# A hybrid encoder block on eight cores: the first weight tile over both queues, the last gate's reciprocal in two turns, the embedding rows split later, and the last sums and transfers regrouped

## The chip, the cores and the metric

The program runs on all 8 cores of one Trainium2 chip. Each core computes its own 256 of the 2048 frames, and no core waits for another. The metric is the device time in microseconds of the slowest core. One set of runs of the kernel before gave 665.75, 666.14 and 669.01 us.

## The reference

One block of a streaming encoder works on `x` (2048 frames x 1024, float32), with residual sums between its parts:

```python
a = rmsnorm(h, g_mix);  z = a @ w_in
mq, mk = silu(causal_dwconv(z[..., q and k of group A], w_qk_conv))      # width 4
mh = head_layernorm(mlstm_chunkwise(mq, mk, mv, mi, mf)) * sigmoid(mo)   # 4 heads x 128
ah = chunk_band_attention(aq, ak, av, rel_bias)                          # 8 heads x 64, band of 576 keys
h = h + concat(mh, ah) @ w_out
h = h + (gelu(gate) * val) @ w_down        # gate, val = causal_dwconv(rmsnorm(h) @ w_up), width 3
h = h + (p @ w_ple) * sigmoid(rmsnorm(h) @ w_ple_gate)
y = rmsnorm(h)
```

`sigmoid(mo)` is the output gate of group A; `p` (256 per frame) is the extra embedding, and `y` is stored transposed, as 1024 rows of 256 frames for each core.

## The kernel before

A product of float32 accuracy is made of three matmuls in a rounded type (`three_products`, L77 to L79): each operand is split into an upper part, rounded by ScalarE (ACT), and a lower part, the difference, made by VectorE (DVE) or GpSimd (POOL). Weights come in panels of 1024 x 128. `Ring` loads a panel on SyncE's queue (SP), ACT rounds it (L150), POOL makes its lower part in two halves (L157), and TensorE (PE) waits for each half. ACT and POOL work 3 panels ahead (AHEAD).

The order of instructions on each engine is written out by hand, so an engine that waits holds up all that stands behind it. Three program parts follow each other:

`in_projection` projects all frames for the keys and values of group A, block by block, then the core's own columns. It opens with the first block: for each of 8 row tiles k, SP loads the tile of x (`load_x`, L373, into the room `all_early`) and a 128 x 512 tile of the key weights (`load_w`, L354, into `w_raw`). Only tile 0 of the weights goes over ACT's own DMA queue. ACT then rounds x (L721) and the weight (L734), DVE subtracts (L991, L996), PE multiplies (`first_step`, L447). The gate of the last head of group A leaves this part as a raw number in `last_gate`.

`attention` goes through n = 0 to 19: 4 pairs of heads c, with 5 turns m each (n = 5 c + m). In turn n DVE adds the bias to the scores of n + 1 (`add_bias`, a custom instruction at L1790), then comes `let_last_out(n)`, then `second_bank(n - 1)` (L1800), which copies half of the turned probabilities out of PSUM. PE's next turn (L1647) waits for that copy. `let_last_out` makes sigmoid(mo) of the last head as 1 / (1 + exp(-mo)): at n = 5 it adds 1, at n = 6 it takes the reciprocal (L1851, 128 x 258), at n = 7 it multiplies the head with it (L1854). While DVE does this, POOL makes the lower parts of the next pair's keys (`lower_keys`, L1510).

`rest_of_block` does the output projection, the FFN, the embedding and the last norm. The embedding rows `p` are rounded by ACT (L2087) ahead of the FFN's first panels, and POOL makes their lower part (L2255) after the panel UP + 5. In the last stage, output tile j ends on DVE with `embed_gate(j)`, `embed(j)` (L2182 to L2190) and, from j = 2, `add_last_square(j - 1)` (L2150), which adds the square of the tile before to a running sum. PE adds that sum over the partitions (L1996), then the square of the last tile (L1999); a root, a reciprocal and a spread (L2030) follow, and DVE scales two tiles of y at a time (L2247), after each of which SP stores them (L1960).

Of the kernel before, what the change touches and what calls it, by code (L numbers as in the profile page):

```python
# [19 lines left out]
P = 128  # L20
BANK = 512
# [194 lines left out]
def in_projection(nc, ring, consts, mixed, last_gate, pairs, early, early_hi, x_lo_room, v_room, z_room, xT, columns, w_in, zA, ident, ones, eps):  # L216
# [6 lines left out]
    with ExitStack() as ctx:  # L223
# [126 lines left out]
        def landed(sp, m):  # L350
            sp.wait_ge(stage_stored[m % 2], ((m - N_A) // 2 + 1) * 16)

        def load_w(queue, k, first):
            queue.dma_start(w_raw[:, k], w_in[k * P:(k + 1) * P, first:first + BANK]).then_inc(w_loaded[k], 16)  # L354

        def place(n, i):
            return FIRST_FILL[n] + i - FIRST_FILL[N_K]
# [9 lines left out]
        @block.sync  # L367
        def _(sp):
            def load_x(b, k):
                if b:  # L370
                    sp.wait_ge(x_split, (b - 1) * KD + k + 1)
                    sp.wait_ge(squared, (b - 1) * KD + k + 1)
                sp.dma_start(x_in[:, k], xT[k * P:(k + 1) * P, b * BANK:(b + 1) * BANK]).then_inc(x_loaded[k], 16)  # L373

            def load_v(k, g):
                sp.wait_ge(wv_rounded if g else wk_split, k + 1)
                first = 2 * M_WIDTH + 2 * g * P
                sp.dma_start(w_raw[:, k, 2 * g * P:2 * (g + 1) * P], w_in[k * P:(k + 1) * P, first:first + 2 * P]).then_inc(w_loaded[k], 16)

            for k in range(KD):  # L380
                load_x(0, k)
                if k:
                    load_w(sp, k, M_WIDTH)
                if k == 1:
                    sp.dma_start(consts.all[:, KD:], columns[:, KD:]).then_inc(constants_loaded, 16)
                if k >= 2:
                    load_v(k - 2, 0)
            load_v(KD - 2, 0)
            load_v(KD - 1, 0)
            for k in range(KD):  # L390
                load_v(k, 1)
            for b in range(1, BLOCKS):
                for k in range(KD):
                    load_x(b, k)
            sp.wait_ge(wv_split, 2 * KD)
            for n in range(RAW):
                ring.load(sp, n)
            for n in range(RAW, OUT):
                m = n - RAW - AHEAD
                if N_A <= m < N_V:  # L400
                    store(sp, m)
                ring.load(sp, n)
# [24 lines left out]
            landed(sp, N_V + 1)  # L427
            pairs.load_values(sp, 1)
            store(sp, N_V + 3)
            for n in range(OUT + 2, OUT + RAW):  # L430
                ring.load(sp, n)
            for s in range(2):
                sp.wait_ge(stage_stored[s], (N_O - N_A) // 2 * 16)
# [282 lines left out]
        def _(act):  # L716
# [13 lines left out]
                nc.scalar.activation(square[k % 2] if k else mean_sq, x_in[:, k], ACT.Square, scale=D ** -0.5).then_inc(squared, 1)  # L730

            def round_wk(k):
                act.wait_ge(w_loaded[k], 16)
                nc.scalar.activation(wk[0][:, k], w_raw[:, k], ACT.Copy).then_inc(wk_rounded, 1)  # L734

            def round_wv(k, g):
                act.wait_ge(w_loaded[k], 32 + 16 * g)
                nc.scalar.activation(wv[0][:, k, g, 0:2 * P], w_raw[:, k, 2 * g * P:2 * (g + 1) * P], ACT.Copy).then_inc(wv_rounded, 1)

            def roots_out(b):  # L740
# [104 lines left out]
                nc.scalar.activation(root, pX[:, 0:Q], ACT.Sqrt, bias=eps[:, 0:1]).then_inc(rooted, 1)  # L845

            nc.scalar.dma_start(consts.all[:, 0:KD], columns[:, 0:KD]).then_inc(x_loaded[0], 16)
            load_w(nc.scalar, 0, M_WIDTH)
            act.wait_ge(ident_made, 5)

            nc.scalar.activation(root_col[:, 0, 0:1], eps[:, 0:1], ACT.Square).then_inc(table_loaded, 1)
# [667 lines left out]
def attention(nc, ring, pairs, mixed, last_gate, gating, mix_hi, mix_lo, xT, h1, h1_loaded, ident):  # L1519
# [14 lines left out]
    with ExitStack() as ctx:  # L1534
# [188 lines left out]
        def _(act):  # L1723
# [28 lines left out]
            for n in range(ALL):  # L1752
                c, m = divmod(n, TURNS)
                exps(n)
                if n == GATE_AT:
                    nc.scalar.activation(last_gate[:], last_gate[:], ACT.Exp, scale=-1.0).then_inc(o_done, 1)
                if c == PAIRS - 2 and m == M_HEADS - 1:
                    act.wait_ge(gated, M_HEADS + 2)
                if n:
                    first_bank(n - 1)  # L1760
                if c + 1 < PAIRS and m == 0:
                    free_slot(c + 1)
                    pairs.round_queries(act, c + 1)
                if c + 1 < PAIRS and 0 < m <= 2:
                    pairs.round_keys(act, c + 1, m - 1)
                if c and m == 3:
                    heads_out(c - 1)
                if m == 3:

                    ring.round_up(act, OUT + c)  # L1770
                if c == PAIRS - 2 and m < M_HEADS:
                    nc.scalar.activation(mix_hi[:, m, :], mixed[:, m, :], ACT.Copy).then_inc(mix_rounded, 1)
# [4 lines left out]
        def _(dve):  # L1777
# [66 lines left out]
            def let_last_out(n):  # L1844

                if n == GATE_AT + 1:
                    dve.wait_ge(o_done, M_HEADS)
                    nc.vector.tensor_scalar(last_gate[:], last_gate[:], 1.0, None, ALU.add).then_inc(gated, 1)
                if n == GATE_AT + 2:
                    dve.wait_ge(gated, M_HEADS)  # L1850
                    nc.vector.reciprocal(last_gate[:], last_gate[:]).then_inc(gated, 1)  # L1851
                if n == GATE_AT + 3:
                    dve.wait_ge(gated, M_HEADS + 1)
                    nc.vector.tensor_tensor(mixed[:, M_HEADS - 1, :], mixed[:, M_HEADS - 1, :], last_gate[:], ALU.mult).then_inc(gated, 1)  # L1854

            nc.vector.memset(sums[:], 1.0)
# [45 lines left out]
def rest_of_block(nc, ring, consts, early, early_hi, begun, x_lo_room, x_room, v_room, mix_hi, mix_lo, h1, h1_loaded, pT, w_proj, ident, ones, eps, out):  # L1902

    FREE = 6
    LAST = 2
    with ExitStack() as ctx:  # L1906
        a = Pools(nc, ctx, "rest")
        x_hi = a.sb("x_hi", [P, KD, Q], fp32r)
# [42 lines left out]
        @block.sync  # L1951
        def _(sp):
            sp.dma_start(p_raw, pT.rearrange("(k p) t -> p k t", p=P)).then_inc(p_loaded, 16)
            sp.dma_start(proj_raw, w_proj.rearrange("(k p) n -> p k n", p=P)).then_inc(p_loaded, 16)
            for n in range(OUT + RAW + AHEAD, len(ring.panels)):
                ring.load(sp, n)
            for c in range(KD // LAST):
                sp.wait_ge(finished, c + 1)
                rows = out[c * LAST * P:(c + 1) * LAST * P, :].rearrange("(k p) t -> p k t", p=P)
                sp.dma_start(rows, y[:, c * LAST:(c + 1) * LAST, :]).then_inc(stored, 16)  # L1960
            sp.wait_ge(stored, KD // LAST * 16)

        @block.tensor
        def _(pe):
# [68 lines left out]
        def _(act):  # L2033
# [50 lines left out]
                    ring.round_up(act, OUT + j + AHEAD)  # L2084
                upper(j, 0)
            act.wait_ge(p_loaded, 32)
            nc.scalar.activation(p_hi, p_raw, ACT.Copy).then_inc(p_rounded, 1)  # L2087
            for j in range(KF):
                ring.round_up(act, UP + 2 * j + AHEAD)
                if j == 0:  # L2090
# [6 lines left out]
                gelu(j)  # L2097
                if 2 <= j < 2 + PROJ_PIECES:
                    nc.scalar.activation(piece_of(proj_hi, j - 2), piece_of(proj_raw, j - 2), ACT.Copy).then_inc(p_rounded, 1)
            round_act(KF - 1)  # L2100
            for j in range(KD):
                for i in range(D_PANELS):
# [16 lines left out]
        def _(dve):  # L2119
# [96 lines left out]
            lower_act(KF - 1)  # L2216
            for j in range(KD):
                if 1 <= j <= PROJ_PIECES:
                    dve.wait_ge(p_rounded, 1 + j)
                    nc.vector.tensor_tensor(piece_of(proj_lo, j - 1), piece_of(proj_raw, j - 1), f32(piece_of(proj_hi, j - 1)),  # L2220
                                            ALU.subtract).then_inc(p_split, 1)
                add(EMBED + j, j, OWN)
# [5 lines left out]
            inverse_root(1, OWN)  # L2228
            dve.wait_ge(root_done, 3)
            for j in range(KD):  # L2230
                embed_gate(j)
                embed(j)
                if j >= 2:
                    add_last_square(j - 1)
            dve.wait_ge(y_done, KD)
            nc.vector.scalar_tensor_tensor(square, y[:, KD - 1, :], 1.0 / D, y[:, KD - 1, :], ALU.mult, ALU.mult).then_inc(last_squared, 1)
# [4 lines left out]
                nc.vector.tensor_scalar(diag[:, c, :], ident[:], last_root[:, c:c + 1], None, ALU.mult).then_inc(diag_done, 1)  # L2241
            dve.wait_ge(root_spread, OWN // P)
            dve.wait_ge(gained, KD)
            for c in range(KD // LAST):
                tiles = slice(c * LAST, (c + 1) * LAST)
                roots = pR[:, None, 0:OWN].to_broadcast([P, LAST, OWN])
                nc.vector.tensor_tensor(y[:, tiles, :], h1[:, tiles, own], roots, ALU.mult).then_inc(finished, 1)  # L2247

        @block.gpsimd
        def _(pool):  # L2250
            for n in range(OUT + 1, len(ring.panels)):
                ring.rest(pool, n + AHEAD)
                if n == UP + 2:
                    pool.wait_ge(p_rounded, 1)
                    nc.gpsimd.tensor_tensor(p_lo, p_raw, f32(p_hi), ALU.subtract).then_inc(p_split, 1)  # L2255


# [109 lines left out]
```

## Time and profile before

| | |
|---|---|
| median of three runs | 666.14 us (665.75 to 669.01) |
| the profiled execution, its own time | 666.04 us |
| its span on the slowest core, core 3 | 664.3 us |
| spans of the eight cores | 661.6 to 664.3 us |
| PE busy | 644.7 us, 97% of the span |
| DVE, ACT, POOL busy | 364.2, 364.9, 359.0 us |

The profile shows the slowest core. PE is busy from end to end, with a few short gaps, and the other three engines are busy about half of the time. 1.7 us of the execution's own time lie outside the span.

### The profile page before, as it was taken

What the parts mean: (1) busy time and instruction counts of PE and PEld (TensorE: products, weight loads), DVE (VectorE), ACT (ScalarE), POOL (GpSimd) and SP (SyncE); (2) the same over time, 40 slices, a digit from 0 to 9 for tenths busy, and PEclk for the clock granted to TensorE, in tenths of its full rate; (3) what the DMA queues carried; (4) which work ended last, traced back from release to release, by engine and by line L of the source; (5) the groups of instructions that cost most, each with busy time, mean ns of one, the idle gap of its engine ahead of it and who ended that gap; (6) DMA issues with size and microseconds to landing.
All of it is one profiled execution on the core that took longest, in us unless ns stands there. A gap on an engine that the chain in (4) does not pass through costs nothing. (4 is left out here: it accounts for less than half of the span.)

```text
span 664.3 us, 12052 instructions; the slowest of 8 cores (661.6 to 664.3 us)
## 1 busy us (share of the span) xinstructions
PE 644.7 (97%) x4650; PEld 600.7 (90%) x4650; DVE 364.2 (55%) x755; ACT 364.9 (55%) x643; POOL 359.0 (54%) x304
## 2 busy tenths in 40 slices
PE   7999999999999999999998999999999999999995
PEld 6899799799889998898897888999999999999994
DVE  5566497573443582485516784465566555341364
ACT  5677476555426653242235674658766666545562
POOL 3842325005005494354133551679988889899960
PEclk9999999999999999999998999999999999999997
DMA  6661318100003474238587841665876666577721
GB/s 166 183 174 48 79 36 182 38 1 1 1 1 71 94 155 122 57 89 193 140 245 188 208 136 33 195 171 154 206 194 181 188 186 179 159 197 192 206 58 64
DMA packets 122385, 85.88 MB, mean 129 GB/s; under 512 B 3412, under 2 KB 113876, under 8 KB 121812
## 3 DMA queue, kind: packets, MB, share of 16 engines
q1 hardware_dynamic: 122040, 84.85, 49.6%
q8 instruction: 37, 0.61, 0.4%
q10 hardware_dynamic: 288, 0.27, 0.1%
q14 instruction: 20, 0.16, 0.1%
HBM read 80.12 MB, written 4.98 MB: 128 GB/s over the span
## 5 line engine op out<-in xcount | busy, mean ns | idle before, releaser
L157 POOL TENSOR_TENSOR w_lo<-w_raw,w_hi 128x512 fp32r<-128x512 f32 (+1 forms) x200 | 253.0, 1301 | 111.0 <-ACT w_hi L150 110.9
L150 ACT ACTIVATE w_hi<-w_raw 128x1024 fp32r<-128x1024 f32 (+1 forms) x100 | 103.5, 1036 | 61.9 <-PE inp_pF L79 33.3
L77 PE MATMUL rest_pF<-rest_x_hi,w_hi 128*128 128x258 f32 (+1 forms) x416 | 118.2, 284 | 1.7 <-DVE rest_x_lo L2129 0.7
L79 PE MATMUL rest_pF<-rest_x_hi,w_lo 128*128 128x258 f32 (+1 forms) x416 | 117.2, 282 | 0.0
L78 PE MATMUL rest_pF<-rest_x_lo,w_hi 128*128 128x258 f32 (+1 forms) x416 | 117.1, 282 | 0.0
L77 PEld LDWEIGHTS rest_pF<-rest_x_hi,w_hi 128*128 128x128 f32 x416 | 78.4, 188 | 2.7 <-DVE rest_x_lo L2129 1.1
L78 PEld LDWEIGHTS rest_pF<-rest_x_lo,w_hi 128*128 128x128 f32 x416 | 78.8, 189 | 0.1
L79 PEld LDWEIGHTS rest_pF<-rest_x_hi,w_lo 128*128 128x128 f32 x416 | 78.6, 189 | 0.0
L1347 POOL TENSOR_TENSOR all_mixed<-all_mixed,inp_square 128x512 f32<-128x512 f32 x16 | 23.7, 1480 | 86.3 <-ACT inp_square L730 85.1
L77 PE MATMUL rest_pF<-rest_act_hi,w_hi 128*128 128x256 f32 x176 | 48.6, 276 | 0.0
L78 PE MATMUL rest_pF<-rest_act_lo,w_hi 128*128 128x256 f32 x176 | 48.6, 276 | 0.0
L79 PE MATMUL rest_pF<-rest_act_hi,w_lo 128*128 128x256 f32 x176 | 48.6, 276 | 0.0
L77 PE MATMUL inp_pF<-inp_x_hi,w_hi 128*128 128x258 f32 (+1 forms) x128 | 44.7, 349 | 0.0
L78 PE MATMUL inp_pF<-inp_x_lo,w_hi 128*128 128x258 f32 (+1 forms) x128 | 43.2, 338 | 0.0
L79 PE MATMUL inp_pF<-inp_x_hi,w_lo 128*128 128x258 f32 (+1 forms) x128 | 43.1, 337 | 0.0
L2156 DVE TENSOR_TENSOR rest_pF<-rest_pF,all_x_room 128x258 f32<-128x258 f32 x44 | 19.0, 434 | 43.7 <-PE rest_pF L79 43.6
L1031 DVE SCALAR_TENSOR_TENSOR inp_conv<-all_z_room,all_consts,inp_conv 128x512 f32<-128x512 f32 x36 | 34.4, 956 | 4.9 <-ACT inp_conv L761 4.0
L77 PE MATMUL inp_pF<-w_hi,inp_x_hi 128*128 128x260 f32 x128 | 36.7, 287 | 0.0
L78 PE MATMUL inp_pF<-w_lo,inp_x_hi 128*128 128x260 f32 x128 | 36.3, 283 | 0.0
L79 PE MATMUL inp_pF<-w_hi,inp_x_lo 128*128 128x260 f32 x128 | 36.2, 282 | 0.0
L77 PE MATMUL inp_pF<-inp_x_hi,inp_wk_hi 128*128 128x512 f32 (+1 forms) x96 | 35.7, 372 | 0.0
L790 ACT ACTIVATE all_v_room<-inp_pF,inp_root_col 128x256 f32<-128x256 f32 x29 | 13.6, 469 | 38.1 <-PE inp_pT L571 19.5
(358 smaller groups left out, 1820.7 us busy)
## 6 DMA issues: line engine op xcount, KB each, us to landing
w_raw<-w_ffn_up SPq DMA_DIRECT2D x44, 512.0 KB, 5.0
w_raw<-w_in SPq DMA_DIRECT2D x20, 512.0 KB, 6.6
all_early<-xT SPq DMA_DIRECT2D x32, 256.0 KB, 5.7
w_raw<-w_ffn_down SPq DMA_DIRECT2D x16, 512.0 KB, 4.2
w_raw<-w_out SPq DMA_DIRECT2D x8, 512.0 KB, 9.4
w_raw<-w_ple_gate SPq DMA_DIRECT2D x8, 512.0 KB, 4.8
zA<-inp_stage SPq DMA_DIRECT2D x8, 416.0 KB, 3.7
w_raw<-w_ffn_down SPq DMA_DIRECT2D x8, 384.0 KB, 3.8
```

The source lines that it names most:

```text
L77: nc.tensor.matmul(out, w_hi(k), x_hi(k), start=start and k == 0, stop=False)
L78: nc.tensor.matmul(out, w_hi(k), x_lo(k), start=False, stop=False)
L79: last = nc.tensor.matmul(out, w_lo(k), x_hi(k), start=False, stop=stop and k == kt - 1)
L150: self.nc.scalar.activation(self.slot(0, n)[:, 0:kt, :], self.raw[:, n % RAW, 0:kt, :], ACT.Copy).then_inc(self.upper, 1)
L157: self.nc.gpsimd.tensor_tensor(self.slot(1, n)[:, ks, :], self.raw[:, n % RAW, ks, :], f32(self.slot(0, n)[:, ks, :]), ALU.subtract).then_ ...
L790: nc.scalar.activation(v_tok[:, i, 2 * g:2 * g + 2, 0:M_DIM], source, ACT.Copy, scale=scale)
L1031: nc.vector.scalar_tensor_tensor(out, z_pad[:, h, src + q:src + q + width], consts.taps[:, q, ch:ch + 1], conv_of, ALU.mult, ALU.add).then ...
L1347: nc.gpsimd.tensor_tensor(mean_sq, mean_sq, square[k % 2], ALU.add).then_inc(sq_added, 1)
L2156: nc.vector.tensor_tensor(bank, bank, rstd[:, 0, :], ALU.mult).then_inc(scaled, 1)
```

## The change

Five places are edited. (1) The first weight tile is loaded in two halves of 256 columns, one over ACT's queue and one over SP's. (2) The reciprocal of the last gate is taken in two halves, in the turns n = 7 and n = 9, and the multiplication moves from n = 7 to n = 12. (3) The rounding of `p` moves on ACT from ahead of the FFN's up-projection to its seventh pair of panels, and POOL's subtraction moves 12 panels on. (4) The sum of the second last square is taken ahead of the last tile's gate. (5) The output is scaled and stored in groups of 2, 3, 2 and 1 tiles, no longer 2, 2, 2 and 2.

```diff
-        def load_w(queue, k, first):
-            queue.dma_start(w_raw[:, k], w_in[k * P:(k + 1) * P, first:first + BANK]).then_inc(w_loaded[k], 16)
+        def load_w(queue, k, halves):
+            for half in halves:
+                at = slice(half * 2 * P, (half + 1) * 2 * P)
+                queue.dma_start(w_raw[:, k, at], w_in[k * P:(k + 1) * P, M_WIDTH + at.start:M_WIDTH + at.stop]).then_inc(w_loaded[k], 16)
...
                 load_x(0, k)
                 if k:
-                    load_w(sp, k, M_WIDTH)
+                    load_whole_w(sp, k)
+                else:
+                    load_w(sp, k, (1,))
...
-            load_w(nc.scalar, 0, M_WIDTH)
+            load_w(nc.scalar, 0, (0,))
...
-                if n == GATE_AT + 2:
+                if n in (GATE_AT + 3, GATE_AT + 5):
                     dve.wait_ge(gated, M_HEADS)
-                    nc.vector.reciprocal(last_gate[:], last_gate[:]).then_inc(gated, 1)
-                if n == GATE_AT + 3:
-                    dve.wait_ge(gated, M_HEADS + 1)
+                    half = slice(0, Q // 2) if n == GATE_AT + 3 else slice(Q // 2, Q)
+                    nc.vector.reciprocal(last_gate[:, half], last_gate[:, half]).then_inc(gated, 1)
+                if n == GATE_AT + 8:
+                    dve.wait_ge(gated, M_HEADS + 2)
                     nc.vector.tensor_tensor(mixed[:, M_HEADS - 1, :], mixed[:, M_HEADS - 1, :], last_gate[:], ALU.mult).then_inc(gated, 1)
...
-            nc.scalar.activation(p_hi, p_raw, ACT.Copy).then_inc(p_rounded, 1)
...
+                if j == 2 + PROJ_PIECES:
+                    nc.scalar.activation(p_hi, p_raw, ACT.Copy).then_inc(p_rounded, 1)
...
+                if j == KD - 1:
+                    add_last_square(j - 1)
                 embed_gate(j)
                 embed(j)
-                if j >= 2:
+                if 2 <= j < KD - 1:
                     add_last_square(j - 1)
...
-                if n == UP + 2:
-                    pool.wait_ge(p_rounded, 1)
+                if n == UP + 2 * (3 + PROJ_PIECES):
+                    pool.wait_ge(p_rounded, PROJ_PIECES + 1)
                     nc.gpsimd.tensor_tensor(p_lo, p_raw, f32(p_hi), ALU.subtract).then_inc(p_split, 1)
```

GATE_AT and PROJ_PIECES are 4. With the edit the two loads of the first weight tile raise its semaphore to 32, and the waits on it are raised to match; the scaling loop and SP's stores go over `LAST = [(0, 2), (2, 5), (5, 7), (7, 8)]`.

On DVE, in turns n = 6 and n = 7 of attention, the kernel before has these rows: the scores' bias (ISA), the reciprocal of `all_last_gate`, the copy of the turned probabilities, and the division of the heads.

```order
L1790 ISA att_x,att_most<-att_pS,all_x_room 128x640
L1790 ISA att_most 128x1
L1793 TENSOR_SCALAR att_neg_most<-att_most 128x1
L1851 RECIPROCAL all_last_gate<-all_last_gate 128x258
L1800 COPY att_ET<-att_pT 128x256
L1821 RECIPROCAL att_rsum<-att_sums 128x5
L1828 TENSOR_TENSOR att_heads<-att_pO,att_rsum 4x128
L1832 TENSOR_TENSOR att_heads<-att_pO,att_rsum 128x2x64 x2
```

The same place of the changed kernel, up to the first half of the reciprocal in n = 7 (L1812 is the copy of L1800):

```order
L1805 TENSOR_SCALAR att_neg_most<-att_most 128x1
L1812 COPY att_ET<-att_pT 128x256
L1833 RECIPROCAL att_rsum<-att_sums 128x5
L1840 TENSOR_TENSOR att_heads<-att_pO,att_rsum 4x128
L1844 TENSOR_TENSOR att_heads<-att_pO,att_rsum 128x2x64 x2
L1802 ISA att_x,att_most<-att_pS,all_x_room 128x640
L1802 ISA att_most 128x1
L1805 TENSOR_SCALAR att_neg_most<-att_most 128x1
L1864 RECIPROCAL all_last_gate<-all_last_gate 128x129
L1812 COPY att_ET<-att_pT 128x256
```

The copy and the division of n = 6 no longer stand behind a reciprocal; in n = 7, and likewise in n = 9, half of one now stands ahead of the copy.

On DVE in turns n = 11 and n = 12, the kernel before:

```order
L1878 TENSOR_TENSOR all_mix_lo<-all_mixed,all_mix_hi 128x258
L1790 ISA att_x,att_most<-att_pS,all_early 128x640
L1790 ISA att_most 128x1
L1793 TENSOR_SCALAR att_neg_most<-att_most 128x1
L1800 COPY att_ET<-att_pT 128x256
```

And the changed kernel there:

```order
L1891 TENSOR_TENSOR all_mix_lo<-all_mixed,all_mix_hi 128x258
L1802 ISA att_x,att_most<-att_pS,all_early 128x640
L1802 ISA att_most 128x1
L1805 TENSOR_SCALAR att_neg_most<-att_most 128x1
L1867 TENSOR_TENSOR all_mixed<-all_mixed,all_last_gate 128x258
L1812 COPY att_ET<-att_pT 128x256
```

The multiplication, whose two inputs lie in SBUF, now stands between the bias and the copy of turn 12.

## Rows read from the trace of the kernel before

**Rows 1.** The page's busy times: us, share of the span, instructions.

```profile
PE 644.7 (97%) x4650; PEld 600.7 (90%) x4650; DVE 364.2 (55%) x755; ACT 364.9 (55%) x643; POOL 359.0 (54%) x304
```

**Rows 2.** Timeline of ACT at the opening: start, duration, instruction, [idle before <- releaser].

```profile
7.00 0.72 ACT L721 ACTIVATE all_early_hi<-all_early,all_consts 128x512 fp32r<-128x512 f32 x1 [3.77 <-DMA all_early<-xT]
8.20 0.63 ACT L734 ACTIVATE inp_wk_hi<-w_raw 128x512 fp32r<-128x512 f32 x1 [0.48 <-DMA w_raw<-w_in]
...
10.91 0.71 ACT L721 ACTIVATE all_early_hi<-all_early,all_consts 128x512 fp32r<-128x512 f32 x1
```

**Rows 3.** DMA issues from 1.2 to 1.8 us: count, size, us to landing.

```profile
w_raw<-w_in ACTq DMA_DIRECT2D x1, 256.0 KB, 6.9
all_early<-xT SPq DMA_DIRECT2D x1, 256.0 KB, 6.7
```

**Rows 4.** Timeline of DVE, turns n = 6 and 7 of attention.

```profile
371.54 1.75 DVE L1851 RECIPROCAL all_last_gate<-all_last_gate 128x258 f32<-128x258 f32 x1
373.21 0.36 DVE L1800 COPY att_ET<-att_pT 128x256 f32<-128x256 f32 x1
373.49 0.17 DVE L1821 RECIPROCAL att_rsum<-att_sums 128x5 f32<-128x5 f32 x1
...
375.22 0.42 DVE L1854 TENSOR_TENSOR all_mixed<-all_mixed,all_last_gate 128x258 f32<-128x258 f32 x1
```

**Rows 5.** Timeline of PE, turns n = 6 and n = 8.

```profile
372.86 0.31 PE L1635 MATMUL att_pS<-att_second_parts 128*128 128x320 f32 x1
...
374.47 1.30 PE L1663 MATMUL att_pO<-att_V,att_ET 128*128 128x64 f32 x10
...
379.23 0.31 PE L1635 MATMUL att_pS<-all_early_hi 128*128 128x320 f32 x1
...
379.93 1.23 PE L1663 MATMUL att_pO<-att_V,att_ET 128*128 128x64 f32 x10
```

**Rows 6.** Timeline of DVE and PE, turn n = 9.

```profile
381.28 0.42 DVE L1800 COPY att_ET<-att_pT 128x256 f32<-128x256 f32 x1
...
382.11 0.44 PE L1647 MATMUL att_pT<-all_ident,att_E 4*128 4x4 f32 x5
```

**Rows 7.** Timeline of POOL, DVE and PE, turn n = 12.

```profile
389.33 1.96 POOL L1510 TENSOR_TENSOR att_second_parts<-all_v_room,att_second_parts 64x832 fp32r<-64x832 f32 x1 [0.65 <-ACT att_second_parts L1499]
...
389.82 0.42 DVE L1800 COPY att_ET<-att_pT 128x256 f32<-128x256 f32 x1
390.17 1.42 DVE L1878 TENSOR_TENSOR all_mix_lo<-all_mixed,all_mix_hi 128x258 fp32r<-128x258 f32 x1
...
390.39 0.74 PE L1647 MATMUL att_pT<-all_ident,att_E 128*128 128x128 f32 x5 [0.40 <-DVE att_ET L1800]
```

**Rows 8.** Timeline of POOL and PE, early in the up-projection.

```profile
452.76 1.30 POOL L2255 TENSOR_TENSOR all_x_lo_room<-all_x_room,all_x_lo_room 128x512 fp32r<-128x512 f32 x1
...
454.41 0.28 PE L78 MATMUL rest_pF<-rest_x_lo,w_hi 128*128 128x258 f32 x1
454.53 0.28 PE L79 MATMUL rest_pF<-rest_x_hi,w_lo 128*128 128x258 f32 x1
455.45 0.36 PE L77 MATMUL rest_pF<-rest_x_hi,w_hi 128*128 128x258 f32 x1 [0.64 <-POOL w_lo L157]
```

**Rows 9.** Timeline of DVE and PE, behind the last product.

```profile
655.33 0.42 DVE L2236 SCALAR_TENSOR_TENSOR all_v_room<-all_early 128x256 f32<-128x256 f32 x1
...
656.00 0.58 PE L1999 MATMUL rest_pR<-all_ones,all_v_room 128*128 128x1 f32 x4
```

**Rows 10.** The four stores of y.

```profile
DMA to landing us min/median/max: 2.4/2.5/2.7
```

**Rows 11.** Timeline of PE, its first matmul of attention.

```profile
353.40 0.58 PE L1634 MATMUL att_pS<-all_early_hi 128*128 128x320 f32 x1 [1.93 <-PEq L223]
```

**Rows 12.** PE from 353 to 357 us, cores 2 and 3: busy, granted clock, DMA share, GB/s.

```profile
353.00:357.00 4.00, 3.28 (x23) 1.00 0.48 107
...
353.00:357.00 4.00, 3.60 (x15) 0.57 0.29 72
```

More of the change, by code:

```diff
@@ L351, in landed, with load_whole_w, keys_in @@
             sp.wait_ge(stage_stored[m % 2], ((m - N_A) // 2 + 1) * 16)
-        def load_w(queue, k, first):
-            queue.dma_start(w_raw[:, k], w_in[k * P:(k + 1) * P, first:first + BANK]).then_inc(w_loaded[k], 16)
+        def load_w(queue, k, halves):
+            for half in halves:
+                at = slice(half * 2 * P, (half + 1) * 2 * P)
+                queue.dma_start(w_raw[:, k, at], w_in[k * P:(k + 1) * P, M_WIDTH + at.start:M_WIDTH + at.stop]).then_inc(w_loaded[k], 16)
+        def load_whole_w(queue, k):
+            queue.dma_start(w_raw[:, k], w_in[k * P:(k + 1) * P, M_WIDTH:M_WIDTH + BANK]).then_inc(w_loaded[k], 16)
+        def keys_in(k):
+            return 16 if k else 32
         def place(n, i):
@@ L732, in round_wk @@
             def round_wk(k):
-                act.wait_ge(w_loaded[k], 16)
+                act.wait_ge(w_loaded[k], keys_in(k))
                 nc.scalar.activation(wk[0][:, k], w_raw[:, k], ACT.Copy).then_inc(wk_rounded, 1)
             def round_wv(k, g):
-                act.wait_ge(w_loaded[k], 32 + 16 * g)
+                act.wait_ge(w_loaded[k], keys_in(k) + 16 + 16 * g)
                 nc.scalar.activation(wv[0][:, k, g, 0:2 * P], w_raw[:, k, 2 * g * P:2 * (g + 1) * P], ACT.Copy).then_inc(wv_rounded, 1)
@@ L1757, in _ @@
                 if c == PAIRS - 2 and m == M_HEADS - 1:
-                    act.wait_ge(gated, M_HEADS + 2)
+                    act.wait_ge(gated, M_HEADS + 3)
                 if n:
@@ L1904, in rest_of_block @@
     FREE = 6
-    LAST = 2
+    LAST = [(0, 2), (2, 5), (5, 7), (7, 8)]
     with ExitStack() as ctx:
@@ L1956, in _ @@
                 ring.load(sp, n)
-            for c in range(KD // LAST):
+            for c, (first, end) in enumerate(LAST):
                 sp.wait_ge(finished, c + 1)
-                rows = out[c * LAST * P:(c + 1) * LAST * P, :].rearrange("(k p) t -> p k t", p=P)
-                sp.dma_start(rows, y[:, c * LAST:(c + 1) * LAST, :]).then_inc(stored, 16)
-            sp.wait_ge(stored, KD // LAST * 16)
+                rows = out[first * P:end * P, :].rearrange("(k p) t -> p k t", p=P)
+                sp.dma_start(rows, y[:, first:end, :]).then_inc(stored, 16)
+            sp.wait_ge(stored, len(LAST) * 16)
         @block.tensor
@@ L2218, in _ @@
                 if 1 <= j <= PROJ_PIECES:
-                    dve.wait_ge(p_rounded, 1 + j)
+                    dve.wait_ge(p_rounded, j)
                     nc.vector.tensor_tensor(piece_of(proj_lo, j - 1), piece_of(proj_raw, j - 1), f32(piece_of(proj_hi, j - 1)),
@@ L2243, in _ @@
             dve.wait_ge(gained, KD)
-            for c in range(KD // LAST):
-                tiles = slice(c * LAST, (c + 1) * LAST)
-                roots = pR[:, None, 0:OWN].to_broadcast([P, LAST, OWN])
+            for first, end in LAST:
+                tiles = slice(first, end)
+                roots = pR[:, None, 0:OWN].to_broadcast([P, end - first, OWN])
                 nc.vector.tensor_tensor(y[:, tiles, :], h1[:, tiles, own], roots, ALU.mult).then_inc(finished, 1)
```

## Prediction

> **What bounds the kernel now.** I read the page's busy times first: PE is busy 97% of the span and no other engine more than 55% [rows 1]. PE is the bound, and time can only be won where it stands still, or lost where it is made to. So I then read the timeline of PE for its gaps at the five places of the change, and beside each gap the timeline of the engine that ends it. All five are short. At the opening, ACT has rounded x and waits 0.48 us for the weight tile [rows 2]. In attention's turn n = 6, PE waits for the copy that stands behind DVE's reciprocal [rows 4, 5]. Early in the up-projection it waits for a panel's lower part, which POOL makes behind the embedding rows [rows 8]. Behind the last product nothing is left but a chain of small steps, in which each tenth counts [rows 9]. Against these stand the places where DVE's work is put: turns n = 7, 9 and 12.
>
> **The opening: -0.48 us.** The tile x0 has landed at 7.0 us, and the weight is rounded from 8.20, after a wait of 0.48 us, so ACT was ready at 7.72 [rows 2]. The weight tile took 6.9 us on ACT's queue; the second x tile, issued in the same moment on SP's queue, took 6.7 [rows 3], and both so landed near 8 us. The second half of the weight now stands on SP's queue right behind x0 and ahead of x1: it should land between x0 at 7.0 and x1 at 7.9, about 7.5, which is before 7.72. The first half is half as long as what landed near 8.1. So the whole wait goes, and not more, since ACT then has its own work. Bounds: 0 (nothing lands sooner) and -1.0 (x0 too lands some half us sooner, since less competes with it). SP has one DMA more to issue ahead of x1, x2 and their weights. ACT takes up x2 at 10.91 without a wait [rows 2], and would now want it at 10.43: this is where the gain would be lost, if at all.
>
> A page of the Trainium skill speaks against this edit: "DMA: Bandwidth & Descriptors", section "Issuing engines are not separate DMA queues", says that DMAs from different engines run on the same 16 DMA engines and interleave, and that issuing from several saves only the sequencer's issue time. By it the two queues would bring nothing, and the sum would be 0.48 us higher. The near-equal landing times [rows 3] agree with the page; the order in which the half stands is the reason why I still expect the gain.
>
> **Attention, turn n = 6: -0.91 us.** From the last score matmul to the next group of value products PE takes 374.47 - 372.86 = 1.61 us in turn 6, and 379.93 - 379.23 = 0.70 us in turn 8, where nothing holds it [rows 5]. The difference is what the reciprocal of 1.75 us costs, since the copy and the division stand behind it [rows 4]. It goes. Bounds: -0.55 and -0.91.
>
> **Turns n = 7 and n = 9: +0.61 us.** A reciprocal of 5 columns takes 0.17 us and one of 258 takes 1.75 [rows 4], so one of 129 takes about 0.94, and holds the next by 0.87 (the next instruction starts 0.08 before the end: 371.54 + 1.75 against 373.21). In turn 9 the copy ends at 381.28 + 0.42 = 381.70 and PE turns at 382.11 [rows 6]. 0.87 later the copy ends at 382.57. In turn 12 PE starts 0.15 us after its copy's end (390.24 and 390.39) [rows 7], so here it starts at 382.72: 0.61 us are lost again, two thirds of what turn 6 won. In turn 7 the two groups that PE has to do between the turns cover the half, so I put it at nothing; without that cover it would cost the same 0.61. Bounds of both together: 0 and 1.2.
>
> **Turn n = 12: +1.69 us.** The multiplication has two inputs in SBUF. It starts where now the copy does, at 389.82. At that time POOL is in a subtraction from 389.33 to 391.29. What becomes of such an instruction on DVE is seen right behind: `all_mix_lo` at 390.17 takes 1.42 us and ends at 391.59, 0.30 after POOL's [rows 7], where the multiplication of the same size took 0.42 at a time when POOL was idle [rows 4]. DVE's copy from PSUM runs in 0.42 beside the same POOL instruction [rows 7]. So the multiplication is held until 391.59, the copy behind it ends at 391.51 + 0.42 = 391.93, and PE turns at 392.08 in place of 390.39. Both POOL's start and DVE's hang on PE's turn 11, so what was won or lost before shifts both alike. The lower bound is that nothing holds it: 0.42 - 0.08 = 0.34.
>
> The Trainium skill, page "SBUF — State Buffer", section "SBUF: two separate sides", states this as a rule: DVE and GpSimd share a port pair as an exclusive lock, taken for a whole instruction by whichever starts first, and a DVE operation with two SBUF inputs needs it against a GpSimd operation that reads SBUF. By that rule, the trace agrees.
>
> **The clock behind that stall: +0.7 us.** PE's gap in turn 12 grows from 0.40 us [rows 7] to 2.1. The nearest gap is the 1.93 us at attention's start [rows 11]. Behind it the granted clock of core 3 was 0.57 on average over 4 us, between the full 2.4 GHz and the lower level of 1.2, while core 2 kept 1.00 behind the same gap [rows 12]. The fall cost core 3 up to 4 x 0.43 = 1.7 us, core 2 nothing. These are the bounds here. I take 0.7, less than half of the upper one, since DVE and ACT have caught up meanwhile, and the core that falls need not be the slowest.
>
> **Up-projection: -0.80 us.** PE starts a matmul each 0.12 us, the last at 454.53, and goes on at 455.45, not 454.65: 0.80 us [rows 8]. POOL's embedding rows take 1.30 us ahead of the awaited half panel, more than the gap, so the gap closes whole. Bounds: -0.5 and -0.9. At its new place the subtraction delays POOL by 1.25 us once. A panel takes PE 24 x 0.12 = 2.9 us and POOL about 2 x 1.3 = 2.6 at most, so POOL has gained some 3 us in the 12 panels between: hidden; without that lead it would cost up to 1.3. ACT's rounding stands where four like ones already stand in the turns before.
>
> **The end: -0.44 us.** With the sum of the second last square taken ahead, the last square starts at 655.00, not 655.33, and ends at 655.42; PE follows 0.14 later, at 655.56, where it now begins at 656.00, as it first had the sum to add [rows 9]. Bounds: -0.33 and -0.44. The regrouped stores I put at nothing: the same bytes leave behind the same first group, the last store has half the bytes but its predecessor more. A store lands 2.4 to 2.7 us after its issue [rows 10], so their spread of 0.3 is the bound to either side.
>
> **Sum.** -0.48 - 0.91 + 0.61 + 1.69 + 0.70 - 0.80 - 0.44 = +0.37 us. The profiled execution took 666.04 us and lies 0.1 below the median of the runs, so the same difference gives 666.5 us for the median.
>
> **Rivals.**
> - The multiplication is not held (0.34 for 1.69, and no clock loss): the sum is -1.68, 664.5 us. For it: POOL starts only 0.49 us ahead of DVE, and if POOL came that much later, DVE would go first. Against it: both follow the same event.
> - It ends slower: the clock falls in turn 12 on the slowest core, for as long as on core 3 [rows 12]. The sum is +0.37 + 1.0 = +1.4, 667.5 us. For it: the gap is longer than one that was enough [rows 11]. Against it: core 2, which kept its clock [rows 12]. It decides once the slowest core's mean clock in the 4 us behind the gap is under about 0.8, where the loss passes the 0.7 us of the forecast.
> - The opening wins nothing, by the rule of the Trainium skill named above or because x2 comes as late as now and PE waits there: +0.85, 667.0 us. For it: the near-equal landings [rows 3], and SP's longer queue. Against it: the half's place ahead of x1.
> - The half reciprocal of turn 7 is not covered: +0.6, 667.1 us.
>
> **Chances and range.** The forecast 0.42, the multiplication not held 0.2, the full clock loss 0.18, the opening without gain 0.1, turn 7 not covered 0.05, something else 0.05. The range goes from the first rival to the second with a little of a third: 664.3 to 667.8 us. A measurement of this kernel can tell about 0.5%, 3.3 us, from no change. All cases named lie within it, so 0.93 is for no change; outside lie only mishaps that no row shows, 0.04 faster and 0.03 slower.
>
> **What would show it.** Right: ACT's first weight rounding without a wait; turn 6 without a gap and turn 9 with one of about 0.6 us behind the copy; the multiplication with about 1.8 us in place of 0.42, and a PE gap of about 2 us behind it; the up-projection's gap gone and none near the 17th panel; L1999 0.14 us behind the last square. Wrong: a multiplication of 0.42 us, a clock that falls for longer than core 3's [rows 12], a new gap of PE in the opening's third tile, or one 12 panels into the up-projection.

## The result and the profile after

The changed kernel takes 669.9 us (median; 667.1 to 671.1 in the compared runs) beside 666.1 for the kernel before: a ratio of 1.0049, with a 95% interval of 1.0041 to 1.0056. By the ratio that is 3.3 us slower (the two medians differ by 3.8). It is a small change, of the size that the prediction took as the least that can be told from none, but its interval lies clear of 1, and the time lies outside the predicted range of 664.3 to 667.8. Every ratio here compares executions of like granted clock: those in which the cores of one die ran at a lower clock are left out, and the four runs near 690 us below, with the kernel before beside them, come from chips where nearly every core's mean clock was 0.91 to 0.95.

The profiled execution took 670.09 us. The page's line of busy times, which answers to [rows 1]:

```profile
PE 649.8 (97%) x4650; PEld 606.7 (91%) x4650; DVE 368.3 (55%) x756; ACT 364.9 (55%) x643; POOL 358.8 (54%) x304
```

PE has the same 4650 instructions as before and is busy 5.1 us longer. So its matmuls run slower somewhere. The spans of the cores and their mean granted clock say on which cores:

```profile
core 0: 668.4 us, clock 0.981
core 1: 664.0 us, clock 0.991
core 2: 666.1 us, clock 0.988
core 3: 661.2 us, clock 0.994
```

Among these four, the lower the clock, the longer the span. Before, all eight cores had 0.992 to 0.995 and 661.6 to 664.3 us. To find the place, the program's work between fixed points is compared, core 3 before with core 0 after, each the slowest of its execution. Times are starts of the same PE instruction.

| stretch | before | after | difference |
|---|---|---|---|
| start to attention's first matmul | 353.40 | 352.22 | -1.18 |
| to the turn of n = 12 | 36.99 | 37.62 | +0.63 |
| to the turn behind the one pause marked issue | 18.81 | 24.82 | +6.01 |
| to PE's wait of 0.3 us for DVE's `all_x_room`, early in the up-projection | 39.38 | 38.73 | -0.65 |
| to the last square's column sum | 206.98 plus 0.44 | 206.40 | -1.02 |
| to the spread over the diagonal | 1.46 | 1.62 | +0.16 |
| to the end of the span | 6.84 | 6.99 | +0.15 |
| sum | 664.3 | 668.4 | +4.1 |

(Before, the column sum of the second last square stood ahead of the last one by 0.44 us, from 655.56 to 656.00.) Not every difference is an edit's, as two different cores are compared: the -0.65 is a wait of 0.74 us for `rest_x_lo` that core 3 had before at 438.59 and core 0 in neither profile. The gap of [rows 8] lies in the stretch of -1.02. One stretch holds more than the whole loss: turn n = 12 itself and the six behind it. At its head, DVE and POOL on core 0 (start, duration, instruction):

```profile
387.12 1.95 POOL L1522 TENSOR_TENSOR att_second_parts<-all_v_room,att_second_parts 64x832 fp32r<-64x832 f32 x1 [0.65 <-ACT att_second_parts L1511]
```

```profile
387.60 1.76 DVE L1867 TENSOR_TENSOR all_mixed<-all_mixed,all_last_gate 128x258 f32<-128x258 f32 x1
389.28 0.41 DVE L1812 COPY att_ET<-att_pT 128x256 f32<-128x256 f32 x1
389.62 0.41 DVE L1891 TENSOR_TENSOR all_mix_lo<-all_mixed,all_mix_hi 128x258 fp32r<-128x258 f32 x1
```

The multiplication took 0.42 us before [rows 4] and takes 1.76 here. It ends at 389.36, 0.29 after POOL's instruction. The hold that `all_mix_lo` had before [rows 7] has gone over to it, and `all_mix_lo` is now free. But behind the multiplication stands the copy for which PE waits. PE on core 0:

```profile
387.48 0.29 PE L1647 MATMUL att_pS<-all_early_hi 128*4 128x288 f32 x1
389.84 0.74 PE L1659 MATMUL att_pT<-all_ident,att_E 128*128 128x128 f32 x5 [2.06 <-DVE att_ET L1812]
390.41 2.19 PE L1675 MATMUL att_pO<-att_V,att_ET 128*128 128x64 f32 x10
...
404.65 1.34 PE L1675 MATMUL att_pO<-att_V,att_ET 128*4 128x128 f32 x10
...
407.16 1.23 PE L1675 MATMUL att_pO<-att_V,att_ET 128*128 128x64 f32 x10
```

The wait is 2.06 us on all eight cores, in place of 0.40. Look at the group of ten value matmuls: 2.19 us behind the wait, and 1.23 from 407.16 on. The granted clock of PE by core, 388 to 400 and 400 to 416 us (busy, clock, DMA share, GB/s):

```profile
core 0: us, PE busy (x), PEclk, DMA share, GB/s
388.00:400.00 12.00, 10.16 (x51) 0.60 0.09 26
400.00:416.00 16.00, 15.65 (x117) 0.87 0.05 16
core 1: us, PE busy (x), PEclk, DMA share, GB/s
388.00:400.00 12.00, 9.94 (x73) 0.86 0.04 9
400.00:416.00 16.00, 15.64 (x129) 1.00 0.11 32
core 2: us, PE busy (x), PEclk, DMA share, GB/s
388.00:400.00 12.00, 9.94 (x58) 0.72 0.02 6
400.00:416.00 16.00, 15.63 (x132) 1.00 0.12 34
core 3: us, PE busy (x), PEclk, DMA share, GB/s
388.00:400.00 12.00, 11.27 (x89) 1.00 0.15 46
```

The clock is at its lower level of 1.2 GHz for a while on seven of eight cores. On core 0 it is there from about 390.5 to 404.1:

```profile
403.00:404.00 1.00, 1.00 (x6) 0.50 0.00 0
404.00:404.50 0.50, 0.50 (x6) 0.89 0.00 0
404.50:405.00 0.50, 0.50 (x6) 1.00 0.00 0
```

In the profile before it was 1.00 on all cores in both stretches. From the turn of n = 12 to the pause marked issue the cores take 24.82, 20.11, 21.67, 19.51, 21.76, 20.21, 20.16 and 21.75 us, in their order; before it was 18.8 on all. Cores 1, 5 and 6 have a clock of 0.86 there and lose about 1.3 us, cores 2, 4 and 7 have 0.72 and lose about 2.9, and core 0 loses 6.0. Core 3 keeps its clock (its 19.51 goes with a wait of 0.25 us for V at 395.91, which cores of other kernels show too, at full clock).

How long a core was down follows from its mean clock. Cores 1, 5 and 6 were down for 12 x 0.14 / 0.5 = 3.4 us, cores 2, 4 and 7 for 6.7, and core 0, from 390.5 to 404.1, for 13.6.

The other places show what the edits are worth. At turn n = 6 no gap is left. At turn n = 9 the half reciprocal leaves one of 0.46 us, here on core 0:

```profile
378.55 0.95 DVE L1864 RECIPROCAL all_last_gate<-all_last_gate 128x129 f32<-128x129 f32 x1
379.42 0.36 DVE L1812 COPY att_ET<-att_pT 128x256 f32<-128x256 f32 x1
```

```profile
379.93 0.41 PE L1659 MATMUL att_pT<-all_ident,att_E 4*128 4x4 f32 x5 [0.46 <-DVE att_ET L1812]
```

One thing beside it: the half reciprocal has one input, and it takes 0.95 us although POOL subtracts from 378.12 to 380.63. The multiplication, with two, was held.

In the list of PE's waits the 0.64 us for POOL's `w_lo` [rows 8] is gone from every core; of that stage core 0 keeps what was there before:

```profile
PE rest_pF L77 <- DVE all_x_room L2180: 0.3, 1, 0.3
```

The ending on core 0, which answers to [rows 9]:

```profile
659.31 0.43 DVE L2252 SCALAR_TENSOR_TENSOR all_v_room<-all_early 128x256 f32<-128x256 f32 x1
```

```profile
657.80 0.28 PE L79 MATMUL rest_pF<-all_x_lo_room,all_early_hi 128*128 128x256 f32 x1
657.92 0.50 PE L2009 MATMUL rest_pR<-all_ones,rest_sq_sum 128*128 128x1 f32 x4
659.79 0.75 PE L2012 MATMUL rest_pR<-all_ones,all_v_room 128*128 128x1 f32 x4 [1.37 <-DVE all_v_room L2252]
661.41 1.22 PE L2043 MATMUL rest_pR<-rest_diag,all_ones 128*128 128x128 f32 x4 [0.88 <-DVE rest_diag L2257]
```

From the last product to the last column sum it is 1.99 us in place of 2.39. The stores land 2.5 us (256 KB), 2.6 (384 KB) and 2.7 (128 KB) after their issue, as before [rows 10].

### The profile page after: what moved, and what is told of

It is laid out like the page before. It is cut to its first block and busy times, and to the rows that moved or that the text cites. A ratio compares the mean times of both kernels' runs of the same rounds, so it can differ in the third digit from the quotient of the medians.

```text
span 668.4 us, 12054 instructions; the slowest of 8 cores (661.2 to 668.4 us)
## 1 busy us (share of the span) xinstructions
PE 649.8 (97%) x4650; PEld 606.7 (91%) x4650; DVE 368.3 (55%) x756; ACT 364.9 (55%) x643; POOL 358.8 (54%) x304
## 5 line engine op out<-in xcount | busy, mean ns | idle before, releaser
L802 ACT ACTIVATE all_v_room<-inp_pF,inp_root_col 128x256 f32<-128x256 f32 x29 | 13.6, 468 | 38.1 <-PE inp_pT L583 19.5
```

Source lines behind the costliest of these rows:

```text
L802: nc.scalar.activation(v_tok[:, i, 2 * g:2 * g + 2, 0:M_DIM], source, ACT.Copy, scale=scale)
```

## The experiments

My theory after the result: by the gate edit (the reciprocal in two halves, the multiplication in turn 12) the multiplication, held by POOL, makes PE stand still for 2.06 us, and PE's clock falls behind that; this, not the wait, is the loss. The rival: another of the edits costs the time, or the wait as such. Ratios are to the kernel before, from runs on the same chip.

**The gate edit taken back.** In the changed kernel:

```diff
-                    act.wait_ge(gated, M_HEADS + 3)
+                    act.wait_ge(gated, M_HEADS + 2)
...
-                if n in (GATE_AT + 3, GATE_AT + 5):
+                if n == GATE_AT + 2:
                     dve.wait_ge(gated, M_HEADS)
-                    half = slice(0, Q // 2) if n == GATE_AT + 3 else slice(Q // 2, Q)
-                    nc.vector.reciprocal(last_gate[:, half], last_gate[:, half]).then_inc(gated, 1)
-                if n == GATE_AT + 8:
-                    dve.wait_ge(gated, M_HEADS + 2)
+                    nc.vector.reciprocal(last_gate[:], last_gate[:]).then_inc(gated, 1)
+                if n == GATE_AT + 3:
+                    dve.wait_ge(gated, M_HEADS + 1)
```

> The changed kernel with the gate edit alone taken back (whole reciprocal at turn 6, multiplication at turn 7; the other four edits stay). Theory: the whole loss over before comes from the multiplication that GpSimd holds at turn 12, the 2.06 us for which TensorE waits there, and the fall of its clock behind it. Then this kernel is below before: 666.07 - 0.48 (opening) - 0.80 (up-projection's wait) - 0.44 (ending) = 664.4 us, and its clock between 388 and 416 us is 1.00 on every core. Rival: the other edits carry the loss (the opening on two queues, the split of the embedding rows or the regrouped stores); then it stays at 667 to 670 us.

Measured: 664.3 us, ratio 0.9971 (0.9961 to 0.9980), 1.9 us faster than before. The clock is 1.00 in both stretches on all cores, and turn 12 waits 0.41 us. The other edits win, within the interval, what they were priced at together (1.72).

**The gate edit alone**, the same lines the other way round, put into the kernel before:

> The kernel before with the gate edit alone. Theory: it has the waits of 0.46 us at turn 9 and of 2.06 us at turn 12 and the clock's fall behind them, without the gains of the other edits: 669.88 + 1.7 = 671.6 us, 670.5 to 672.5. Rival (the other edits carry the loss): the gate edit costs only its waits, 666.07 - 0.55 + 0.46 + 1.66 = 667.6 us at most.

Measured: 671.2 us, ratio 1.0074 (1.0060 to 1.0088), 4.9 us slower. The wait of 2.06 us is there on all cores; four of eight keep the clock this time, and cores 1, 2, 3 and 7 go to 0.72 and take 21.6 to 21.75 us to the pause. Its slowest core is one of these, core 3. The rival's 667.6 is excluded.

**The wait filled with work.** In the changed kernel, on PE:

```diff
+                if n == 12:
+                    pe.wait_ge(biased, n + 2)
+                    for _ in range(12):
+                        nc.tensor.transpose(pS[(n + 1) % 2][:, 0, 0:P], ident[:], ident[:])
                 turn(n)
```

> The changed kernel, with 12 more transposes of the identity on TensorE in the place where it waits at turn 12, into a score bank that is free there; nothing reads them. The multiplication is held as before and turn 12 begins as late as before; only TensorE is not idle. Theory: the clock falls because TensorE stands idle for 2.06 us; with the fill it stays at 1.00 between 388 and 416 us on all cores, the way from turn 12 to the turn behind the pause marked issue is 18.8 us on all cores in place of 19.5 to 24.8, and the time is 669.88 - 3.8 = 666 us, 665.3 to 666.8. Rival: the clock falls for another reason (all engines together, or chance), or the loss is the wait itself: then nothing is won, 669 to 670 us.

Measured: 665.7 us, ratio 0.9995 (0.9986 to 1.0004). PE on core 0:

```profile
387.52 1.53 PE L1724 MATMUL att_pS<-all_ident 128*128 128x128 f32 x12
389.63 0.74 PE L1659 MATMUL att_pT<-all_ident,att_E 128*128 128x128 f32 x5 [0.58 <-DVE att_ET L1816]
390.21 1.23 PE L1675 MATMUL att_pO<-att_V,att_ET 128*128 128x64 f32 x10
```

The turn comes as late as before: 2.37 us after the last score matmul's start here (387.26), 2.36 in the changed kernel. The multiplication still takes 1.77. But the ten value matmuls behind take 1.23 us and not 2.19, seven cores need 18.8 us to the pause and one 19.5, and the clock is 1.00 on all. So it is the idle stretch that lets the clock fall, and the fall costs 1.0049 - 0.9995 = 0.54%, 3.6 us. The gate edit's waits themselves cost 0.9995 - 0.9971 = 0.24%, 1.6 us, where the steps gave 1.39 and cores with full clock show 1.18 (35.59 and 36.77 us to turn 12).

**The wait half filled**, with 6 transposes in place of 12:

> The changed kernel with 6 transposes of the identity in TensorE's wait at turn 12 in place of 12 (12 left 0.58 us of the 2.06 and kept the clock at 1.00 on all cores). They take about 0.85 us, which leaves a wait of about 1.3 us. Theory (the clock's fall follows the length of the idle stretch): a fall on fewer cores than with 2.06 us or on none: 666 to 668 us. Rival (any wait over 1 us there brings the whole fall): 669 to 670 us, seven of eight cores below 1.00 between 388 and 416 us.

Measured: 665.7 us, ratio 0.9992 (0.9983 to 1.0002). A wait of 1.23 us is left, and the clock stays at 1.00 on all eight cores. The effect is not in proportion to the wait: at 1.23 us it is nought in this one profile, at 2.06 it is there on two to seven of eight cores by the profile.

**The multiplication behind the copy**, still in turn 12:

```diff
+            def multiply(n):
                 if n == GATE_AT + 8:
...
                 if n:
                     second_bank(n - 1)
+                multiply(n)
```

> The changed kernel with the multiplication still in turn 12 and still held by GpSimd's instruction (1.3 us or more), but placed behind VectorE's copy of turn 11's second bank and not ahead of it. Theory (it is not the hold that costs but who stands behind it): the wait at turn 12 goes from 2.06 back to 0.40 us, the clock stays at 1.00, and the time is that of the changed kernel without its gate edit, less turn 6's 0.55 and with turn 9's 0.46: 664.3 - 0.55 + 0.46 = 664.2 us, 663.6 to 665. Rival: the hold passes to the next bias addition, and turn 13 or 14 waits over 1 us in turn 12's place: 667 us or more.

Measured: 663.9 us, ratio 0.9968 (0.9956 to 0.9980). POOL and DVE on core 0:

```profile
385.68 1.96 POOL L1522 TENSOR_TENSOR att_second_parts<-all_v_room,att_second_parts 64x832 fp32r<-64x832 f32 x1 [0.65 <-ACT att_second_parts L1511]
```

```profile
386.18 0.42 DVE L1812 COPY att_ET<-att_pT 128x256 f32<-128x256 f32 x1
386.52 1.40 DVE L1869 TENSOR_TENSOR all_mixed<-all_mixed,all_last_gate 128x258 f32<-128x258 f32 x1
```

It is held as well, until 387.92, 0.28 after POOL's end, but PE waits 0.41 us at turn 12, and the clock is 1.00 on all cores in both stretches. Four cores need 18.8 us to the pause; the other four wait 0.24 us for V, as core 3 of the changed kernel did, and need 19.5. Two instructions have changed places, and 0.81%, 5.4 us, lie between the two kernels. By the Trainium skill (page "SBUF — State Buffer", section "SBUF: two separate sides"), of a DVE instruction with two SBUF inputs and a GpSimd instruction that reads SBUF the one that starts second waits for the whole of the other. The trace agrees in both kernels, where POOL starts 0.48 and 0.84 us ahead; what the hold costs is decided by who stands behind.

**Both late parts in turn n = 8.** The first half stays in n = 7; the second half and the multiplication go behind the copy of n = 8, where DVE waited 1.48 us for ACT and POOL is idle:

```diff
...
+            def let_rest_out(n):
+                if n == GATE_AT + 4:
+                    nc.vector.reciprocal(last_gate[:, Q // 2:Q], last_gate[:, Q // 2:Q]).then_inc(gated, 1)
+                    dve.wait_ge(gated, M_HEADS + 2)
+                    nc.vector.tensor_tensor(mixed[:, M_HEADS - 1, :], mixed[:, M_HEADS - 1, :], last_gate[:], ALU.mult).then_inc(gated, 1)
...
                     second_bank(n - 1)
+                let_rest_out(n)
```

> The changed kernel with the gate's second half reciprocal and the multiplication both in turn 8, behind the copy of turn 7's second bank, where VectorE waits 1.48 us for ScalarE's rounding (375.4 to 376.9 us in the changed kernel) and GpSimd runs nothing (375.4 to 378.1 us). Theory: 0.95 + 0.42 us fit in there, no wait of TensorE at turns 6, 9 and 12 is left and the clock is 1.00 between 388 and 416 us: 664.4 (the changed kernel without its gate edit) - 0.55 to - 0.91 for turn 6 = 663.5 us, 663.0 to 664.2. Rival: the loss is elsewhere, 667 us or more; or the multiplication is held there too and passes 0.5 us or more on to turn 8 or 9: 664.5 us or more.

Measured: 663.6 us, ratio 0.9966 (0.9952 to 0.9979). DVE on core 0:

```profile
376.78 0.95 DVE L1867 RECIPROCAL all_last_gate<-all_last_gate 128x129 f32<-128x129 f32 x1
377.77 0.43 DVE L1869 TENSOR_TENSOR all_mixed<-all_mixed,all_last_gate 128x258 f32<-128x258 f32 x1
378.34 0.66 DVE L1852 TENSOR_TENSOR all_mix_lo<-att_pX,all_mix_hi 128x256 fp32r<-128x256 f32 x3
```

The same multiplication takes 0.43 us where POOL is idle, and turns 6 and 9 have no gap.

This run and the one before it also give the size of the three waits of the gate edit. From attention's start to turn 12, cores with full clock take 35.59 us in the kernel before, 34.60 here, 35.12 with the multiplication behind the copy and 36.77 in the changed kernel. So turn 6 wins 0.99, turn 9 gives back 0.52, and the held multiplication ahead of the copy costs 1.65.

**The opening alone**, the diff's edits of the weight tile put into the kernel before:

> The kernel before with the opening edit alone. Theory (the two halves land earlier side by side): ScalarE's wait for the first weight tile shortens on all cores and the time goes down by 0.48 us, to 665.7 us. Rival (the two halves share the engines, and the slowest core of an execution is one on which the first tile of xT is late, 6.8 to 7.2 us): the cores' mean arrival at the attention stage is earlier (0.2 to 0.5 us), that of the slowest is not, and the time stays at 666.1 to 666.4 us.

Measured: 665.2 us, ratio 0.9992 (0.9982 to 1.0001). The point, 0.5 us, is what was predicted, but the interval just reaches no change.

**The embedding edit alone, and the last sums and transfers alone**, each out of the diff, in the kernel before:

> The kernel before with the embedding edit alone (rounding and splitting of p eight panel pairs later). Theory: the wait of 0.64 us for GpSimd's w_lo in the up-projection and 0.16 us of late halves around it go, and nothing new waits: 666.0 - 0.80 = 665.2 us. Rival (the split collides with the later panels, or the panels around the old place were late for another reason): 666 us or more.

> The kernel before with the last sums and the last transfers regrouped, and nothing else. Theory: TensorE's last two waits go from 1.67 and 0.87 us to 1.37 and 0.87, and the columns behind them shorten by 0.1 to 0.4, so 666.0 - 0.44 = 665.6 us; the stores of 256, 384, 256 and 128 KB land no later than four of 256. Rival: the last scaling and the last transfer take back 0.1 to 0.3 us: 665.8 to 666.1.

They took 694.8 and 694.5 us beside 695.4. With so small a difference and clocks so low no ratio is given, and the time of each edit by itself stays unmeasured. **Both together:**

> The kernel before with the embedding edit and the two edits of the ending, without the opening edit and the gate edit. Theory: 0.80 us in the up-projection and 0.44 us at the ending are won and nothing is lost: 666.0 - 1.24 = 664.8 us. Rival (0.5 us or more of it is given back on the way between them or at the stores): 665.3 us or more.

Measured: 687.3 us beside 688.4, ratio 0.9986 (0.9973 to 0.9998), 1.0 us faster. The 1.24 lie within its interval; the rival's limit of 0.74 us does too, so this run doesn't decide between them.

**The changed kernel once more:**

> The changed kernel once more, on another occasion. Theory: the wait of 2.06 us at turn 12 is there on all eight cores; the stretch at half clock behind it is 4 us on some, longer on others, and not on the same cores as in the first profile, so the way from turn 12 to the turn behind the pause marked issue takes 19.5 us where the clock holds, some 20.2 or 21.7 where it falls, up to 24.8. The time is 668 to 671 us. Rival (core 0 is slow by its own nature): again core 0 alone has 24.8 us.

The time missed the 668 to 671 us that were expected: 695.9 us, beside 695.4 for the kernel before, which decides nothing. But around turn 12 six of its cores show a clock of 1.00. The wait of 2.06 us is on all eight cores; now cores 4 and 5 fall to 0.72 and take 21.5 and 21.6 us, and the other six, core 0 among them, keep their clock and take 18.8 (one 19.5). So it is not core 0's nature: which cores fall, and for how long, is different in each execution.

**Beyond the change.** Since a filled wait keeps the clock, the kernel with both late parts in n = 8 also got 9 and 6 transposes of the identity in PE's two waits at the ending:

```diff
+                spare = begin(GATES + 2 * KD)
+                for _ in range(9):
+                    nc.tensor.transpose(spare[:, 0:P], ident[:], ident[:])
                 pe.wait_ge(last_squared, 1)
...
                 last.then_inc(summed, 1)
+                for _ in range(6):
+                    nc.tensor.transpose(spare[:, 0:P], ident[:], ident[:])
```

> The kernel of the run idle_place (663.6 us) with 9 and 6 transposes of the identity in TensorE's two waits at the ending (1.37 us for the last square and 0.88 us for the diagonal), into a bank that is free. Theory (a wait of 1.37 us halves the clock there: 0.76 and 0.50 between 658 and 666 us): the clock stays at 1.00, the two column sums take 0.4 in place of 0.75 us and the spread over the diagonal 0.7 in place of 1.22 us, so 662.8 us. Rival: the transposes delay what they precede, or the clock falls all the same: 663.6 us or more.

Measured: 662.6 us, ratio 0.9949 (0.9936 to 0.9963), the fastest kernel of this study. PE on core 5:

```profile
651.93 1.18 PE L2015 MATMUL rest_pF<-all_ident 128*128 128x128 f32 x9
653.43 0.61 PE L2018 MATMUL rest_pR<-all_ones,all_v_room 128*128 128x1 f32 x4 [0.32 <-DVE all_v_room L2260]
653.90 0.85 PE L2021 MATMUL rest_pF<-all_ident 128*128 128x128 f32 x6
654.91 0.71 PE L2051 MATMUL rest_pR<-rest_diag,all_ones 128*128 128x128 f32 x4 [0.16 <-DVE rest_diag L2265]
```

The spread over the diagonal takes 0.71 us on all eight cores; without the fill it took 1.22 or 1.23 on four and 0.95 on one. The column sums did not shorten (0.61 in both), so the expectation held for one of its two parts. The 1.0 us between the two medians isn't clear of noise, as the intervals of the two ratios overlap. By the profiles the way from the last product to the span's end shrank by 0.34 us on the mean of the cores, from 10.36 to 10.02.

## Why the prediction was wrong

The step that failed is **the clock behind that stall**, +0.7 us with 1.7 as the upper bound. It measures 3.6 us over the runs (1.0049 against 0.9995) and 6.0 on the slowest core of the profile. That the clock might fall there was foreseen; the size of the term was wrong, and a clock that falls for longer than core 3's, which the prediction named as a sign of being wrong, is what came. The rest of the sum comes out together. Without the clock term the sum was 0.37 - 0.70 = -0.33 us; with the clock held by the fill, the changed kernel is at 0.9995 (0.9986 to 1.0004), which is -0.3 us, give or take 0.6.

Two readings led to the wrong size. First, I took the length of a fall from one place [rows 12], where core 3 was down for part of 4 us. Behind turn 12 three cores were down for as long, three for twice as long and core 0 for four times as long. One fall is an example, not a bound. The other cores of the profile before wouldn't have shown a longer one: behind the gap of 1.93 us six of eight fell, each with a mean clock of 0.84 from 351 to 362 us, about 3.5 us at the lower level. But they would have shown that core 2, which kept its clock and was weighed against core 3, was one of only two. Why a fall behind turn 12 lasts 3.4, 6.7 or 13.6 us stays open; no run here tells. Second, I discounted because the core that falls "need not be the slowest". With eight cores and the slowest one as the metric it is the other way round: the core that falls longest becomes the slowest. In 14 of 20 compared runs the slowest core had a mean clock of 0.981 to 0.984, which core 0 has in the profile. The discount should have been a markup. The rival with the full fall named the mechanism, but took its price from the same row: 667.5 us.

Step by step:

- **Opening** (-0.48): in keeping with the runs, but its time isn't shown. ACT's first weight rounding starts at 7.04 us on the mean of the cores, before at 7.94; four cores have no wait there, the others 0.23 to 0.46, where it was 0.48 to 1.50. The cores reach attention 0.52 us earlier on the mean (353.20 and 352.68), the latest of them 0.25 later (353.71 and 353.96); alone it won 0.5, with an interval that reaches nought. On core 0, the slowest, ACT's wait is still 0.46 us, where the prediction had none. For the rival by which it wins nothing speak that wait and the latest core; against it, that the cores' mean arrival is 352.38 to 353.04 us in all eight profiles with the edit at these clocks and 353.20 and 353.51 in the two without.
- **Turn 6** (-0.91): its gap is gone, which won 0.99.
- **Turns 7 and 9** (+0.61): no gap in turn 7, 0.46 us in turn 9, which cost 0.52. Of turns 6, 7 and 9 together, cores with full clock in both profiles (2 and 7 before, 3 and 4 after, from 351 to 387 us) take 35.59 and 36.77 us from attention's start to turn 12. Less the 1.66 of turn 12 that is -0.48, where -0.30 was predicted.
- **Turn 12** (+1.69): 2.06 less 0.40 is 1.66, on every core. The multiplication is held until 0.29 us after POOL's instruction. The rival by which it is not held is excluded.
- **Up-projection** (-0.80): its gap is gone on all cores, none has come 12 panels on. From PE's wait of 0.3 us for `all_x_room` to the start of the last product's last matmul, a way on which no other edit acts, the eight cores take 205.11 us on the mean before and 204.23 after: 0.88 won. In the runs' times it was measured only together with the ending: 1.0 us of 1.24.
- **Ending** (-0.44): somewhat less. From the last product to the span's end the eight cores take 10.50 us on the mean before and 10.18 after, 0.32 less.
- **Stores** (0): they land as predicted; what the regrouping is worth by itself isn't measured.

## What to carry to other kernels

Before an instruction is put into a free-looking slot of DVE, look at what runs on POOL at that moment and at who waits for what stands behind it; the same held multiplication cost 5.4 us more ahead of the awaited copy than behind it. On a kernel that is bound by TensorE, price an idle stretch of about 2 us as the wait plus a fall of the clock that no single profile bounds, and take the worst of the cores, not the mean. Read the clock of all cores behind the nearest gap, not of two. Where such a wait can't be avoided, some matmuls without a use keep the clock: twelve transposes won 3.6 us here.

## What was not expected of the hardware

- PE's wait of 2.06 us was the same on every core and in every execution, but the fall behind it was not: seven, four and two of eight cores in three profiles, at a cost of 0 to 6.0 us.
- Behind 1.23 us of wait in the same place no core's clock fell, and none fell with 0.58 or 0.41, one profile each for 1.23 and 0.58.
- The clock stayed low although PE was busy: on core 0 PE was busy for all of the 12 us from 392 to 404, at 0.50.
- At the ending, the same fill took the diagonal's matmuls from 0.71 to 1.23 us, by core, to 0.71 on all.
